# A second feed-forward product in seven half-depth products: one decoder layer on one core

### Which function is being tuned?

```
h = layer_norm(ALPHA * h + attention(h, memory))
y = layer_norm(ALPHA * h + square(relu(h @ w_ff1)) @ w_ff2)     # w_ff1 1024x4096, w_ff2 4096x1024
```

### What does the change do?

For three of the four quarters, the second product is computed by blocks of two by two with seven products in place of eight. An output chunk pair (j, j+4) and the two depth halves of its weights form a weight matrix of two by two blocks, each 128x512: a11 and a12 are the first and second four row blocks of chunk j, a21 and a22 those of chunk j+4. The hidden rows form another: "11" and "12" are hidden chunk i for the first and second 288 tokens, "21" and "22" those of chunk i+4, i from 0 to 3. One such pair is a *unit*: four units a quarter, twelve in all. With sums of weights and mixed rows

The core of the diff:

```
+FF_ORDER = (0, 4, 1, 5, 2, 6, 3, 7)
+TURN = (1, 5, 2, 6, 3, 7, 4)
+FF_LOW, FF_RING, AHEAD = 5, 14, 12
@@ sync
-        weights(C_XO + 4, CHUNKS)
+        for r in range(2 * PAIRS * (QUARTERS - 1) + PAIRS):
+            for e, c in enumerate(loaded_pair(r)):
+                if r == 0:
+                    sp.wait_ge(lo_ready, LATE - 1 + e)
+                elif r == 1:
+                    sp.wait_ge(S("half_done"), 2 * KB + KB + 2)
+                else:
+                    sp.wait_ge(*block_lo(last_block_of(r - 2, e)))
+                sp.dma_start(ff_raw[:, r % 2, e], A["w"][c]).then_inc(raw_loaded[r % 2], 16)
@@ gpsimd
-        with pool.Fori(LATE // WIDE, CHUNKS // WIDE) as g:
...
+        for b in range(BLOCKS):
+            pool.wait_ge(hi_ready, LATE + b + 1)
+            nc.gpsimd.tensor_tensor(ff_w(b)[1], ff_from(b)[0], ff_w(b)[0].bitcast(f32), sub).then_inc(lo_ready, 1)
@@ tensor
-        quarter(0, KB, 2 * KB)
...
+        def product(m, k):
+            b = block_of(m, k)
+            bank_free(b)
+            pe.wait_ge(*block_lo(b))
+            hi, lo = ff_w(b)
+            for i in range(KB // 2):
+                if m % PAIRS == 0:
+                    pe.wait_ge(*row_ready(m // PAIRS, k, i))
+                x_hi, x_lo = operand(k, i)
+                for j, (w, x_) in enumerate(((hi, x_hi), (hi, x_lo), (lo, x_hi))):
+                    ins = nc.tensor.matmul(ff_bank(b), lhsT=w[:, i], rhs=x_, start=(i == j == 0),
+                                           stop=(i == KB // 2 - 1 and j == 2))
+            ins.then_inc(S("ff_p"), 1)
...
+        for q in range(QUARTERS):
+            if q:
+                for n in FF_ORDER:
+                    direct_chunk(q, n)
+            for m in range(PAIRS * q, PAIRS * q + PAIRS if q < QUARTERS - 1 else PAIRS * q):
+                for k in TURN:
+                    product(m, k)
@@ scalar
+        def block_hi(b):
+            src, ready = ff_from(b)
+            act.wait_ge(*ready)
+            if b < FF_LOW:
+                act.wait_ge(S("half_done"), 2 * KB + KB + 4)
+            elif b < FF_RING:
+                act.wait_ge(S("half_done"), 4 * KB)
...
+            A_(ff_w(b)[0], src, ACT.Copy).then_inc(hi_ready, 1)
...
+        for i in range(PAIRS):
+            k = KB + 2 * i
+            if i > 1:
+                step_free(0, i)
+            relu_half(k, i, "12")
+            for b in {2: (0, 1), 3: (4,)}.get(i, ()):
+                block_hi(b)
+            row_hi("t1", row_of_step(i, "11"), 0, i)
+            relu_half(k + 1, i, "22")
...
+            for b in {2: (2, 3)}.get(i, ()):
+                block_hi(b)
+            row_hi("t2", row_of_step(i, "11"), 0, i)
+            row_hi("t3", row_of_step(i, "12"), 0, i)
+            row_hi("t4", row_of_step(i, "21"), 0, i)
+        for b in range(FF_LOW, AHEAD):
+            block_hi(b)
@@ vector
+        for i in range(PAIRS):
...
+            first_mixed(0, i, hf[:, i])
+            if i == 1:
+                sum_for(0, 5)
+            if i == 3:
+                sum_for(0, 3)
+                sum_for(0, 7)
+            row_lo("t1", row_of_step(i, "11"), 0, i)
...
+            if i == 2:
+                sum_for(0, 6)
+            rest_mixed(0, i, hf[:, i + 4])
+        for b in range(7, AHEAD + 1):
+            sum_ahead(b - AHEAD - 1)
...
+        def unit(q, j):
...
+            dve.wait_ge(*hi_at("p1", q, j))
+            scaled_add("11", p(1))
+            sum_ahead(block_of(m, 1))
+            sum_ahead(block_of(m, 5))
+            after(2)
...
+            sum_to(rows["21"], rows["21"], p(4))
+            sum_ahead(block_of(m, 4))
```

More of the change, by code:

```diff
@@ L102, in build @@
+HI_AT, LO_AT, NEW_AT, TAKEN_AT = [counted(a) for a in (HI_AT, LO_AT, NEW_AT, TAKEN_AT)]
 def build(nc, A):
@@ L1184, in _ @@
                     part_average(1)
[L1185 to L1192, removed]
@@ L1194, in _, with by_block @@
-        quarter(0, KB, 2 * KB)
-        for q in range(1, QUARTERS - 1):
-            quarter(q, 0, 2 * KB)
-        quarter(QUARTERS - 1, 0, KB)
+        def by_block(b, out, spans, xs, kbs, opens, closes):
+            (hi, lo), (first, stop) = ff_w(b), (kbs[0][0], kbs[-1][0])
+            for kb, needs in kbs:
+                for ready in needs:
+                    pe.wait_ge(*ready)
+                for bank, (a, c) in zip(out, spans):
+                    for j, (w, x_) in enumerate(((hi, xs[0]), (hi, xs[1]), (lo, xs[0]))):
+                        ins = nc.tensor.matmul(bank[:, 0:c - a], lhsT=w[:, kb % 4], rhs=x_[:, kb, a:c],
+                                               start=(opens and kb == first and j == 0), stop=(closes and kb == stop and j == 2))
+            return ins
@@ new lines, in direct_chunk @@
+        def direct_chunk(q, n):
+            b = chunk_block(q, n)
+            bank_free(b)
+            bank_free(b + 1)
+            for h in range(2):
+                pe.wait_ge(*block_lo(b + h))
+                hi, lo = ff_w(b + h)
+                for i in range(4):
+                    for p in range(2):
+                        for j, (w, part) in enumerate(((hi, 0), (hi, 1), (lo, 0))):
+                            ins = nc.tensor.matmul(ff_bank(b + p), lhsT=w[:, i], rhs=h2[part][p][:, 4 * h + i],
+                                                   start=(h == i == j == 0), stop=(h == 1 and i == 3 and j == 2))
+                ins.then_inc(S("ff_p"), 1)
@@ L1198, in _, with last_ready, last_span @@
+        def last_ready(kb):
+            return [lo_at("lo", QUARTERS - 1, kb)]
+        def last_span(p):
+            return ((LAST[p].start, LAST[p].stop),)
+        for q in range(QUARTERS):
+            if q:
[4 more added lines that the diff above has]
+                    product(m, k)
         for p, part in enumerate(LAST):
@@ L1656, in _ @@
         act.wait_ge(S("half_taken"), 2 * KB)
         act.wait_ge(S("h1_whole"), KB)
[L1658 to L1675, removed]
-                for j in {3: (0, 1), 4: (2, 3), 5: (4, 5, 6, 7)}.get(k, ()):
-                    second_affine(1, j)
@@ L1697, in _ @@
+        for b in range(LAST_BLOCK + AHEAD, BLOCKS):
+            block_hi(b)
         for j in range(KB):
@@ L2395, in added @@
-        def added(q, first=False):
-            for j in range(KB):
-                dve.wait_ge(gemm_done, q * (2 * KB) + C_FF + KB + j + 1 - 2 * KB)
-                for h, half in enumerate(HALVES):
-                    r, bank = res[:, j, half], out_pair(j)[h][:, 0:HALF]
-                    if first:
-                        ins = V.scalar_tensor_tensor(r, r, ALPHA, bank, mul, add)
-                    else:
-                        ins = V.tensor_tensor(r, r, bank, add)
-                ins.then_inc(taken[j % 2], 1)
+        TT = V.tensor_tensor
```

377 lines of the change are left out of this document (334 added, 43 removed).

### What does the profiler show before the change?

The page is one execution under the profiler, slowest core; times in us unless marked ns, Lnnn a source line. Parts: engine busy times, 40 slices in busy tenths (PEclk is TensorE's granted clock), DMA queues, the critical chain, the costliest instruction groups (busy, mean ns, idle before and its releaser), DMA issues.

```text
span 1142.5 us, 22764 instructions
## 1 busy us (share of the span) xinstructions
PE 1116.3 (98%) x9642; PEld 1068.1 (93%) x9642; DVE 525.6 (46%) x970; ACT 429.6 (38%) x774; POOL 413.5 (36%) x210
## 2 busy tenths in 40 slices
PE   7999999999999999999999999999999999999995
PEld 7998978998999999999998599999999999999995
DVE  5889658763675535766103436431122122112237
ACT  6565314232144522337434426761133133214214
POOL 5433141011132433456642335554334333333302
PEclk9999999999999999999999999999999999999997
DMA  8224423001127222334547552233222222222102
GB/s 244 86 92 138 118 93 118 3 21 38 41 90 85 93 84 74 122 112 145 195 156 256 203 190 90 74 111 111 75 82 85 92 75 77 90 87 80 38 1 83
DMA packets 46863, 115.67 MB, mean 101 GB/s; under 512 B 15536, under 2 KB 18096, under 8 KB 46384
## 3 DMA queue, kind: packets, MB, share of 16 engines
q1 hardware_dynamic: 40880, 109.10, 29.4%
q10 hardware_dynamic: 5888, 5.18, 2.3%
HBM read 103.26 MB, written 7.53 MB: 97 GB/s over the span
## 4 chain that ended last, share of the span: by engine, by line
PE 88%; DVE 4%; ACT 4%; DMA 1%; SPq 1%; POOL 1%; issue 1%; ACTq 0%; DVEq 0%; POOLq 0%
PE bank L606 73%; PE bank L917 3%; PE bank L627 1%; PE bank L689 1%; PE bank L1107 1%; PE bank L1095 1%; PE bank L1077 1%; SPq L455 1%; ACT w_hi L1222 1%; DMA w_raw<-w 1%; ACT bank L1501 1%; PE bank L860 1%; PE bank L1051 1%; PE bank L975 1%; PE bank L974 1%
## 5 line engine op out<-in xcount | busy, mean ns | idle before, releaser
L544 POOL TENSOR_TENSOR w_lo<-w_raw,w_hi 128x1024 fp32r<-128x1024 f32 x68 | 169.1, 2488 | 345.2 <-ACT w_hi L1222 345.2
L606 PE MATMUL bank<-x_hi,w_hi 128*128 128x288 f32 x608 | 184.2, 303 | 0.0
L606 PE MATMUL bank<-x_lo,w_hi 128*128 128x288 f32 x608 | 179.4, 295 | 0.0
L606 PE MATMUL bank<-x_hi,w_lo 128*128 128x288 f32 x608 | 178.8, 294 | 0.0
L1222 ACT ACTIVATE w_hi<-w_raw 128x1024 fp32r<-128x1024 f32 x112 | 118.7, 1059 | 154.0 <-PE bank L606 117.9
L606 PEld LDWEIGHTS bank<-x_hi,w_hi 128*128 128x128 f32 x608 | 113.9, 187 | 5.8 <-issue 4.3
L606 PEld LDWEIGHTS bank<-x_hi,w_lo 128*128 128x128 f32 x608 | 114.4, 188 | 0.0
L606 PEld LDWEIGHTS bank<-x_lo,w_hi 128*128 128x128 f32 x608 | 114.2, 188 | 0.0
L586 POOL TENSOR_TENSOR w_lo<-w_raw,w_hi 128x1024 fp32r<-128x1024 f32 x28 | 67.1, 2397 | 101.3 <-ACT w_hi L1222 101.3
L586 POOL TENSOR_TENSOR w_lo_more<-w_raw,w_hi_more 128x1024 fp32r<-128x1024 f32 x28 | 67.1, 2398 | 100.6 <-ACT w_hi_more L1222 100.6
L606 PE MATMUL bank<-hid_hi,w_hi 128*128 128x288 f32 (+2 forms) x256 | 76.5, 299 | 0.0
(11 more groups left out here) (416 smaller groups left out, 3167.4 us busy)
## 6 DMA issues: line engine op xcount, KB each, us to landing
w_raw<-w SPq DMA_DIRECT2D x148, 512.0 KB, 3.5
kv<-kT SPq DMA_DIRECT2D x16, 512.0 KB, 7.1
kv<-v SPq DMA_DIRECT2D x16, 512.0 KB, 7.5
u<-u SPq DMA_DIRECT2D x32, 105.5 KB, 2.3
xraw<-xT SPq DMA_DIRECT2D x4, 576.0 KB, 7.2
sst<-sdelta SPq DMA_DIRECT2D x4, 512.0 KB, 6.0
sdelta_out<-sst ACTq DMA_DIRECT2D x4, 512.0 KB, 3.0
w_raw_third<-w SPq DMA_DIRECT2D x4, 512.0 KB, 3.5
```

The source lines that it names most:

```text
L544: nc.gpsimd.tensor_tensor(wlo[:, s], raw[:, s % RAW], whi[:, s].bitcast(f32), sub)\
L606: ins = nc.tensor.matmul(bank[:, 0:b - a], lhsT=w[:, kb], rhs=cols_of(m, kb, a, b), start=(opens and i == 0 and j == 0), stop=(closes and ...
```

### How fast was the old version?

| | |
|---|---|
| time, median of 3 runs | 1144.85 us (1144.43 to 1147.02) |
| profiled execution, first to last instruction | 1142.5 us |
| TensorE busy | 1116.3 us, 98% |
| VectorE, ScalarE, GpSimd busy | 525.6, 429.6, 413.5 us |
| feed-forward stretch without another engine in the chain | 718.74 to 1111.90 |
| one product of a quarter (384 matmuls of 288 columns) | 51.2 us |
| moved by DMA | 115.67 MB, 101 GB/s in the mean |

### Did it help?

Run time went down by 0.71%.

| | before | after |
|---|---|---|
| median of 4 runs each | 1145.93 us (1144.43 to 1147.70) | 1137.38 us (1137.29 to 1140.59) |
| ratio, 95% interval | | 0.9929 (0.9906 to 0.9952) |
| profiled execution, span (time) | 1142.5 | 1138.7 (1140.59) us |
| feed-forward part, first matmul of its second chunk to its last | 410.6 us | 403.9 us |

The page of after, against the earlier trace rows: the span and granted clock, and from the page the busy times, the chain's shares and the instruction fetch.

A forecast was written before the change was run, and what follows sets the result against it. The prediction took TensorE, busy for 98%, as the bound. Its terms, -19.2 + 1.6 + 3.7 + 1.4 + 2.4 = -10.1 us, gave 1134.7 us, likeliest 1128 to 1141, with an 8-in-10 range of 1125 to 1145.

The forecast's parts named there:

- 144 matmuls: Second matrix, three quarters: 84 matmuls replace 96 per pair, 144 fewer at 0.1333 us each, saving 19.2 us.
- mixed row of the fourth pair: First quarter: row split 4.4 us after the first matrix's end (T), wanted by TensorE at 2.8; wait 1.6 us.
- bank of block 8: First quarter's second matrix: first bank free at T+18.1 (T: first matrix's end), wanted at T+14.4; wait 3.7 us.
- third and fourth unit: First quarter's second matrix: the two units after the bank wait start 0.7 us late each, 1.4 us.
- two turns: The other two turns from first to second matrix: second mixed row late by 1.2 us each, 2.4 us.
- clock behind block 8: A granted clock under 1.00 after the stalls would break the sum; no time was entered for it.
- What bounds it: Whole kernel: TensorE bounds it, busy for 98%, every other engine for less than half.
- The price of the lock: VectorE's SBUF-only operations exclude GpSimd's; a blocked VectorE operation leaves about 0.55 us exclusive for 512 elements, 0.31 for 288.
- The port's excess in the next two units: Units with four sums need 11.8 us of VectorE-GpSimd port time against 11.2; 0.7 us late each entered, 1.4 us.
- (a): Whole kernel: look-ahead covers every turn, all added work is hidden, 1125.7 us; chance 0.22.
- (b): Three quarters: VectorE-GpSimd port becomes the bound, 1145.7 to 1155.7 us, middle 1150.7; decides from 6.4 lost a quarter; chance 0.13.
- (c): Second-matrix stretches: matmul spacing stretches from 0.133 to 0.152 us, so 84 take as long as 96, 1144.9 us; chance 0.05.

The follow-up runs named there:

- e10: Changed kernel with look-ahead 8 in the first quarter's second product, growing to 12 in the next first matrix, and turns reordered on both engines; 1130.76 us, ratio 0.9879.
- e5: Changed kernel with GpSimd filling the low parts of the first quarter's 44 weight blocks with zeros instead of subtracting; 1128.46 us, one run.
- e1: Changed kernel with three of the second unit's weight sums behind the first unit's additions on VectorE, and ScalarE's first-product copy ahead of blocks 6 to 11; 1138.43 us.
- e4: Changed kernel with weight blocks made 8 ahead of TensorE instead of 12; 1134.27 us, ratio 0.9906.
- e3: Changed kernel with VectorE's weight sum behind the mixed rows at the last chunk of a first matrix; 1139.43 us, ratio 0.9949.
- e8: Changed kernel with VectorE's weight sum and ScalarE's two weight blocks behind the mixed rows at the turns; 1136.41 us, ratio 0.9929.
- e2: Changed kernel with mixed rows of the first quarter's third and fourth pair ahead of the first unit's sums and of blocks 3 and 4; 1141.63 us, ratio 0.9969.
- e6: Changed kernel with look-ahead 8, turns reordered on both engines, and the fourth pair's first mixed row ahead of the last two sums; 1135.45 us, ratio 0.9917.

### Why was the prediction nearly right, step by step?

What each wait takes from TensorE is counted from start to start, less 0.133 (0.17 in the last quarter) a matmul, and includes the matmul behind it, which starts its successor some 0.1 late.

| term | predicted | measured |
|---|---|---|
| 144 matmuls | -19.2 | -19.2 to -19.6 (e10's remainder) |
| mixed row of the fourth pair | 1.6 | 1.9 |
| bank of block 8 | 3.7 | 4.1 |
| third and fourth unit | 1.4 | 0.7 |
| two turns | 2.4 | 3.1 |
| clock behind block 8 | 0, named as a risk | 2.4 |
| turn of the last quarter | not named | 0.7 |
| sum | -10.1 | -6.3 (the two ends: -6.7) |

- **What bounds it**: right. TensorE still does, and nothing but the named waits came between, up to 0.4 us.
- **The mixed row**: right in place, and in the kind of cause (sums and blocks ahead of the rows); the exact size is luck. The split ends at 774.53, T+4.4 as worked out, and TensorE is idle for 1.60. But ScalarE took the fourth pair's first bank at 769.00, T-1.1, where T+0.6 was worked out: 1.7 early. The way from there to the split was 1.7 longer, half of it because the split met GpSimd's block 4 and took 1.29 us, where a split of that size took 0.45 at 776.41.
- **The bank of block 8**: right in place, cause and size. Block 10 ends at 786.50, T+16.4 (worked out: T+17), the sum behind it 1.7 later, the first addition at 788.62, T+18.5 (T+18.1). The price of the lock, by which VectorE and GpSimd exclude one another, held as well: the sum was issued as GpSimd began another block (the last of the five that end at 787.71), took 1.73 in place of 0.69, and ended 0.54 behind that block's end (0.55 was taken). The Trainium skill (SBUF — State Buffer, section SBUF: two separate sides) has the blocked engine wait for the whole of the other's instruction, which would leave all of 0.69 behind; the trace agrees on the lock, and shows 0.54 of the 0.69 left. e5 shows that without GpSimd's work the wait is gone, e1 and e4 that the sums ahead of the additions turn it into idle time of TensorE: with the sums moved, block 8 doesn't wait.
- **The port's excess in the next two units**: too dear; the prediction's own port sum gives 0.6 a unit, not the 0.7 that it entered. It showed once, 0.41 idle; in quarters two and three, where I took 0, there is none.
- **The turns**: 1.2 each was worked out (its four pieces add to 7.1, not 7.2, so 1.1) and 1.30 idle came, from the two causes named (e3, e8).
- **The failed step is the clock.** The forecast took each wait at its idle time, and named a lower clock only as what would break the sum. It fell in the 3.88 us wait, and cost 2.4 us more. It is the largest part of what is missing between -10.1 and -6.7 (and between forecast and median, 2.7). The rest is the last quarter's turn, 0.7, and some 0.3 to 0.4 a wait (starting up, and 0.1 to 0.2 more idle time than worked out), less the port's 0.7. The 0.4 between -6.3 and -6.7 is the same 0.4 that e10 has over 19.2. One reading of the rows was off without touching the sum: in the earlier trace rows VectorE works 8.3 to 11.5 us, not 7 to 11.
- **Rivals.** (a), all hidden: refuted, 12.5 of the 19.2 us did not come. (b), the port as bound: the alternation is there, but the units of quarters two and three don't wait at all, and 6.4 lost a quarter was not reached there (1.6 at the turn is all); in the first quarter 9.1 were lost, at three places and by the clock, not spread over the units. (c), longer spacing: refuted, 336 matmuls take 44.7 us busy, 0.133 each.
- **Still open**: what order of the queues would remove the row's 1.6 (e2 and e6 only moved it; it went in e5, where GpSimd doesn't subtract); the two 0.7 us waits of e4 and e10, which the rows put behind a sum, but which no run took away by order alone; how much of the 9 us is GpSimd's rate and how much the lock, beyond the estimate at e5; and a look-ahead of 8 throughout with only the turns changed, which would tell what the growing look-ahead of e10 adds.

### What carries over to other kernels?

When an operation count falls on the bounding engine, the saving can come in full (here 19.2 of 19.2), and what is left of it is decided by the queues of the helpers at the turns: walk them in order, ahead of any average of busy shares, and look for work for later that stands ahead of work that frees a buffer now. More look-ahead is not safer: 12 cost 4 us and the clock in the first quarter, 6 cost 5.6 us in all of them, and one that starts short and grows, with the turns changed, was the best. Price a long wait of TensorE with the slower clock as well.

### What the chip showed that I had not expected

- Inside the feed-forward part the granted clock fell to its lower level with each wait of 3.15, 3.88, 4.20, 4.49, 4.69, 8.73 and 10.05 us, here and in the experiments, with matmuls 0.24 us apart, and with none of 0.4 to 2.70.
- The same wait doesn't cost the same. In e3 and e8 TensorE waits 3.88 and 3.87 us at block 8, as in the change, until 786.69 and 785.19. The clock fell only after it, and the slow stretch was 3.4 us in one and 6.8 in the other:

```profile
787.05:790.46 3.41, 3.32 (x15) 2.97 (x14) 3.24 (x6) 2.08 (x4) 3.41 (x3) 0.50 0.32 89
786.40:793.23 6.83, 6.04 (x26) 5.70 (x25) 6.00 (x7) 1.85 (x4) 6.83 (x6) 0.50 0.47 154
```

- Counted from start to start, the slow stretches of all these waits cost 1.4 to 2.8 us beyond the wait. The 2.4 of the change is one draw of these, so a difference of a microsecond between two kernels that both have such a wait tells nothing by itself.
- A wait costs more than its idle time: behind 1.60 idle, 1.9 from start to start.
- GpSimd's 512-element subtraction takes 1.47 us in the mean with VectorE's sums beside it, where 1.24 to 1.3 was worked out from 288 and 1024 (those that meet no sum take 1.26 to 1.31); filling the same 512 with zeros takes 0.53, and leaves VectorE's sums at 0.685.
